# In the expert loop, GpSimd issues the row gather of item i+1 ahead of the result store of item i-1

## The edit

GpSimd's loop is rewritten. The store becomes a function of its own, gather 1 is taken out ahead of the loop, and each turn of the loop issues the gather of item i+1 first and the store of item i-1 after it. The last store follows the loop. Every wait keeps its semaphore and its count for the item that it speaks of, and no other engine's list is touched.

```diff
                     pool.indirect_dma_start(out=scr["token"],
                                             out_offset=bass.IndirectOffsetOnAxis(ap=slots_i[:, t, c:c + 1], axis=0),
                                             in_=token[:, t:t + 1], in_offset=None).then_inc(s_sc, 16)
-            pool.wait_ge(s_sc, 16 * OT * TOP)
-            gather(0)
-            with pool.Fori(0, n) as i:
-
-
-                pool.wait_ge(s_xt, i * 4 + 4)
-                gather(i + 1)
+            def store(i):
                 pool.wait_ge(s_yte, i * 4 + 4)
                 pool.dma_start(scr["y"][bass.ds(i * ITEM, ITEM), :].rearrange("(a p) d -> p a d", a=2),
                                yr[:, :, :]).then_inc(s_y, 16)
+
+            pool.wait_ge(s_sc, 16 * OT * TOP)
+            gather(0)
+            pool.wait_ge(s_xt, 4)
+            gather(1)
+            with pool.Fori(1, n) as i:
+                pool.wait_ge(s_xt, i * 4 + 4)
+                gather(i + 1)
+                store(i - 1)
+            store(n - 1)
             pool.wait_ge(s_y, n * 16)
             pool.wait_ge(s_x, n * 32 + 32)
```

## The computation

```python
def expert_block(args):
    tok, e = args
    xb = x_pad[tok]                              # rows of 128 tokens, gathered
    g = xb @ w_gate[e] + b_gate[e]
    u = xb @ w_up[e] + b_up[e]
    g = jnp.minimum(g, SWIGLU_LIMIT)
    u = jnp.clip(u, -SWIGLU_LIMIT, SWIGLU_LIMIT)
    act = (u + 1.0) * (g * jax.nn.sigmoid(SWIGLU_ALPHA * g))
    return act @ w_down[e] + b_down[e]
...
out = out.reshape(cap, D) * slot_weight[:, None].astype(out.dtype)
y = jnp.zeros((T + 1, D), out.dtype).at[slot_token].add(out)[:T]
```

## The kernel as it stood

| what | value |
|---|---|
| timed runs, median (range) | 3602.28 us (3600.88 to 3613.12) |
| the profiled execution: its own time, as far as it is recorded, is the span | 3607.3 us |
| expert loop from the first gate product of item 1 to that of item 31 | 1857.86 to 3459.75 us of the span, 30 items |
| one item in that stretch | 53.40 us |
| granted TensorE clock in it, share of full speed | 0.92 |
| busy share of the DMA engines in it, bytes moved | 0.84, 261 GB/s |
| PE, DVE, ACT busy in it | 1361.55, 1160.55, 980.12 of 1601.89 us |

### Profiler output for the unedited kernel

The page is one execution under the profiler, slowest core; times in us unless marked ns, Lnnn a source line. Parts: engine busy times, 40 slices in busy tenths (PEclk is TensorE's granted clock), DMA queues, the critical chain, the costliest instruction groups (busy, mean ns, idle before and its releaser), DMA issues. The chain is left out here.

```text
span 3607.3 us, 64501 instructions
## 1 busy us (share of the span) xinstructions
PE 2875.9 (80%) x25403; PEld 2242.4 (62%) x25403; DVE 2054.5 (57%) x2976; ACT 1448.6 (40%) x2101; POOL 356.3 (10%) x373
## 2 busy tenths in 40 slices
PE   5958898888986776999189889889888888888970
PEld 4824444444544443444188889889888888888970
DVE  2015657648462442222367676777677677777665
ACT  2012221221213221222165655656666665665551
POOL 0010000000000000000410110111111011011013
PEclk9968899999997566999589899999999899999995
DMA  4152212101102113222478888888888888888758
GB/s 151 55 195 65 85 52 77 44 21 50 44 27 91 44 44 110 82 75 69 137 238 257 257 264 255 267 265 254 266 264 260 257 255 266 260 259 259 254 168 285
DMA packets 468042, 597.42 MB, mean 166 GB/s; under 512 B 20896, under 2 KB 420008, under 8 KB 466952
## 3 DMA queue, kind: packets, MB, share of 16 engines
q1 hardware_dynamic: 434824, 485.41, 42.3%
q0 software_dynamic: 33152, 111.15, 9.7%
HBM read 513.79 MB, written 82.72 MB: 165 GB/s over the span
## 5 line engine op out<-in xcount | busy, mean ns | idle before, releaser
L1701 DVE SCALAR_TENSOR_TENSOR e_w<-e_raw,e_w 128x2048 f16<-128x2048 f32 x384 | 872.6, 2286 | 308.0 <-ACT e_w L1696 305.6
L1793 PE MATMUL e_acc<-e_xT,e_w 128*128 128x160 f16 x12288 | 862.8, 233 | 1.0 <-ACT e_xT L1945 1.0
L1793 PEld LDWEIGHTS e_acc<-e_xT,e_w 128*128 128x128 f16 x12288 | 855.1, 98 | 1.7 <-ACT e_xT L1945 1.2
L1696 ACT ACTIVATE e_w<-e_raw 128x2048 f16<-128x2048 f32 x384 | 728.8, 1913 | 33.4 <-DMA e_raw<-in_w_gate 33.4
L1793 PE MATMUL e_acc<-e_a,e_w 128*128 128x160 f16 x6144 | 477.7, 245 | 2.6 <-DVE e_a L1910 2.5
L1793 PEld LDWEIGHTS e_acc<-e_a,e_w 128*128 128x128 f16 x6144 | 473.0, 104 | 3.0 <-DVE e_a L1910 2.7
L1784 PE MATMUL e_tr<-ident,e_xg 80*128 80x80 f16 x1024 | 73.0, 265 | 292.4 <-DMA e_xg<-scratch_xn,e_idx 292.4
L748 PE MATMUL a_ps_x<-a_fw,xnT 128*128 128x512 f32 x560 | 259.2, 602 | 0.0
L748 PE MATMUL a_ps_l<-a_fw,xnT 128*128 128x512 f32 x528 | 251.0, 607 | 7.6 <-ACT a_fst L651 7.6
L1784 PEld LDWEIGHTS e_tr<-ident,e_xg 80*128 80x128 f16 x1024 | 67.3, 141 | 298.5 <-DMA e_xg<-scratch_xn,e_idx 246.3
L574 DVE CUSTOM_DVE_ANT_0 a_lg<-a_ps_l,a_drop 128x144 f32<-128x144 f32 (+7 forms) x64 | 49.6, 774 | 304.9 <-PE a_ps_l L712 304.7
(11 more groups left out here) (263 smaller groups left out, 3101.7 us busy)
## 6 DMA issues: line engine op xcount, KB each, us to landing
e_raw<-in_w_gate SPq DMA_DIRECT2D x128, 1024.0 KB, 9.0
e_raw<-in_w_up SPq DMA_DIRECT2D x128, 1024.0 KB, 6.0
e_raw<-in_w_down SPq DMA_DIRECT2D x128, 1024.0 KB, 5.3
scratch_y<-e_yr POOLq DMA_DIRECT2D x32, 640.0 KB, 4.9
scratch_proj<-a_fst POOLq DMA_DIRECT2D x68, 256.0 KB, 2.3
scratch_y<-a_start SPq DMA_DIRECT2D x8, 2080.0 KB
a_fw<-in_w_in POOLq DMA_DIRECT2D x8, 2048.0 KB, 9.1
m_gate<-scratch_proj SPq DMA_DIRECT2D x8, 1024.0 KB, 5.1
```

What stands on the lines that cost most here:

```text
L1696: act.activation(w[:, q, 0, :, :], raw[:, q, :, :], ACT.Copy, scale=WS).then_inc(s_hi, 1)
L1701: dve.scalar_tensor_tensor(out=w[:, q, 1, :, :].rearrange("p k f -> p (k f)"), in0=raw[:, q, :, :].rearrange("p k f -> p (k f)"), scalar=W ...
L1793: last = pe.matmul(acc[f % ACC][:, 0:ITEM], w[:, q, wp, k, c:c + P], x[:, k, xp, :], start=(k == 0 and p == 0), stop=(k == KT - 1 and p == ...
```

## A guess before measuring

PE's 8.0 us waits for gathered rows were taken to lengthen items 2 to 31; 30 items x (53.40 - 45.27) = 244 us off 3607.3 gives 3363 us of span, 3358 us as timed, range 3332 to 3432 us.

## Measured

Change in run time: -6.7%.

The changed kernel takes 3366.34 us (median of 5 runs, 3361.56 to 3379.91), the kernel before 3609.54 us (median of 5 runs, 3600.88 to 3617.11). The ratio is 0.933, with a 95% interval of 0.9315 to 0.9353: 243 us less. The forecast was 3358 us with a range of 3332 to 3432 us.

What follows compares the result with a forecast made beforehand.

Steps and rivals of the forecast that it cites:

- The stall: PE's wait for gathered rows before turning them, items 2 to 31: 8.0 us each, 240.3 us in all, forecast to go.
- What the gather costs: POOL's gather steps, from slow profile rows: 13.7 us on POOL, rows landing about 10 us later, some 20 us to spare.
- E + 22: Forecast landing of the gather's last rows: 22 us after the end of an item's up products on PE.
- What is late next: PE's down products would wait 1.1 us for DVE's third `e_a` piece; PE, DVE and ACT set 45.27 us an item.
- The store: POOL's store of the turned result, now behind the whole gather: not delayed, as POOL is free 14 us earlier.
- The transfers: Gather traffic meeting weight loads: ACT's added wait taken as 0; other bounds 1.4 or 2.6 us an item.
- The sum: Over the loop, 30 items x (53.40 - 45.27) = 244 us off the profiled execution, giving 3358 us.
- A: Rival: DMA transfers become the loop's bound at 292 GB/s, 47.7 us an item, 3432 us; chance 0.14.
- B: Rival: POOL's indirect DMAs and DVE's splits hold each other up, 47.2 us an item, 3416 us; chance 0.03.
- C: Rival: no gain, 261 GB/s is the ceiling and PE's stall moves to ACT's weight waits, 3602 us; chance 0.03.
- D: Rival: slower, whole items move at 254 GB/s, 54.9 us an item, 3647 us; chance 0.02.
- E's length: Rival: PE alone bounds the loop at 43.3 us an item, gain 303 us, 3299 us; chance 0.02.

Runs made afterwards that it cites:

- e1_numbers_early: Changed kernel with only the gather's token numbers ahead of the store, its two indirect row DMAs behind it again; 3375.85 us, ratio 0.936 to the kernel before.

## Looking back

### Why the prediction was right, and where its reasoning was not

- **The stall.** It was forecast to go whole, 8.0 us an item, and went: 292.4 us to 52.4 us of idle time, the 52 us of gather 0.
- **What the gather costs.** This step failed in its sizes, on the safe side, and in its cause. I took the steps of the slow rows as the gather's own (13.7 us on POOL, rows at E + 22, slack 20 us). Without the store ahead they are 9.1 us on POOL (1905.32 to 1914.41), and by the landings of the trace the rows are there at E + 18 with 27 us to spare. And I put the whole gain down to the earlier start, "held by a store that stood ahead of it in POOL's list". The runs show that the store cost the gather twice, and that taking away either cost is enough: with the late moment kept and the store behind it the item is 45.29 us, with the early moment kept and a store ahead of it 45.19 us; only late and behind a store makes 53.15 us.
- **What is late next.** Forecast: a wait of 1.1 us for the third piece of `e_a`, and a loop of 30.91 + 14.36 = 45.27 us. Measured: 1.34 us, 0.39 us for the buffer that ACT frees, and 45.20 us. That DVE is on this loop is shown by the runs that took work from it (43.15, 43.14 us), and that ACT is, by the same work put on ACT at two moments (43.98, 43.14 us).
- **The store** is issued at 14.73 us after the first gate product as before, and costs nothing.
- **The transfers.** Value taken 0, and ACT waits for no weights. The load that I had named as the tightest landed 4.1 us ahead of its split, and the one behind it 3.1 us (medians of the trace; at the least 3.7 and 2.7 us). The wait of 1.4 us that the Trainium skill's rule on the turns of the queues (DMA: Bandwidth & Descriptors, section "SWDGE vs HWDGE vs iDMA") would have left in my estimate did not come with one gather; with the rows gathered twice ACT waits half a microsecond an item, and the loop does not show it.
- **The sum.** 30 x 8.20 = 246 us where 244 were forecast. The median of all runs of before is 3609.54 us, 7 us above that of the three that I had, and the changed kernel's median is 8 us above the forecast: most of that distance is the base.
- **The rivals.** A named 292 GB/s as what the engines can do; the loop moved 307, and other kernels 322 and 331, so its ceiling was one of demand. B is refuted for DVE: its 384 splits take 2275 to 2294 ns each again, as in the earlier trace rows. Its reading of POOL's rows, 0.94 us while DVE rests and up to 3.03 us while it works, was right, and is what the late gather with and without a store shows; my sum of the gather's steps counted such a wait as a step of its own. C and D did not come, and E's length only where DVE was relieved of `take_y`.

### What to carry to other kernels

When a wait for a gather stands in a profile, read what its small DMA and its rows met on the way, not only when they were issued: a store of 640 KB just ahead made 20.5 us of a chain of two dependent transfers that takes 12.4 us at the same moment without it, from whichever queue it came. Count the bytes ahead, but look also at what else travels just then: a quarter of that store left the chain as long as it was. Moving a prefetch ahead of a store in program order gains twice, by the earlier start and by the free way, and here one of the two was enough. After such a change look for the next wait in an item that had no stall in the profile before: it gave the new length to 0.1 us; and when work is moved to an engine with rest, put it where that rest is.

### What the runs showed of the hardware that was not expected

- A share of the DMA engines near 1 did not mean that they were full. It was 0.98 at 307 GB/s and 1.03 at 322 GB/s without a wait of ACT for weights, 1.04 at 322 GB/s with half a microsecond of such waits an item (rows twice), and 1.08 at 331 GB/s with 3 us an item (rows three times).
- The delay by a store ahead is not proportional to it: 640 KB ahead of the late gather cost 7.9 us of PE's time an item, 160 KB some 0.9 us, of which 0.7 us are the later issue. That the longer item shifts the loads which the gather meets is not the reason, as the first late gather already waited 7.34 us; the lull between two weight loads that only the larger store fills is the likely one, and was not tested.
- A store of the same size ahead costs the numbers 1.3 us when both are issued right after the transposes (5.3 us from issue to landing against 4.0), and 5 us when both are issued 16 us into the item (7.5 against 2.5). By the packets no weights travel beside the numbers in the first case, and some 820 weight packets in the second.
- POOL's indirect DMAs waited for DVE and not the other way round: no split of DVE took more than 2351 ns in any kernel here (2294 ns before and after the change), while an indirect DMA of 0.92 us took some 3 us beside a split, and 5.5 us where DVE's work left no gap (e1_numbers_early).
